# A hybrid decoder layer on 8 cores: the output projection starts among the last gates, and ScalarE copies out half of the folded products

### Which function is being tuned?

```python
def reference(x, mem, ...):                              # x (4, 4096, 2048), mem (4, 256, 2048)
    y = hybrid_mixer(x, w_in, conv_w, ..., w_pool, w_out)  # pooling | Griffin RG-LRU, then @ w_out
    x = layer_norm(ALPHA * x + y, ln1_g, ln1_b)
    y = memory_cross_attention(x, mem, w_q, w_k, w_v, w_o)
    x = layer_norm(ALPHA * x + y, ln2_g, ln2_b)
    y = jnp.square(jax.nn.relu(x @ w_ff1)) @ w_ff2         # hidden 8192
    return layer_norm(ALPHA * x + y, ln3_g, ln3_b)

def hybrid_mixer(x, ...):
    u_pool, u_lru, u_gate = split(x @ w_in)                # 1024 channels each
    y_pool = multiscale_pool(u_pool, w_pool, ...)          # 4 groups, windows 2/4/8/16, a linear map each
    h = rg_lru(causal_depthwise_conv(u_lru), w_a, w_x)     # gates by head, then a scan over the tokens
    return concat(y_pool, h * gelu(u_gate)) @ w_out
```

### What was edited?

ScalarE copies the odd groups of the folded products, VectorE the even ones, with a semaphore each. In the last step of each pass the first 12 of 16 steps of the contraction of two tiles of the output projection (tiles 0 and 3, of four) are issued around the gates and pooling maps; `out_first` then does tiles 2 and 1 and the last four steps of all. In the recurrent steps of pass 1 the second gate comes one quarter of a projection later. Moment sums come one group later behind the output projections and in attention; a transposition stands at k = 14 instead of 13, and the third group of attention's output goes to another PSUM bank.

```diff
+def out_order(p):
+    ys = [8 + head(p, i) for i in range(24 - 16 * p - 8, 24 - 16 * p)]
+    return [6, 7, 4, 5, 2, 3] + ys[:6] + [0, 1] + ys[6:]
+def wo_bank(h, c):
+    return 4 + 2 * h if c == 2 else c % 4
...
+def kv_count(t, u):
+    return (kv_units(t) + u) // 2 + 1
...
-            def proj4(p, order, chunk):
-                slots = []
-                for i in range(4):
+            def mixed(p, k):
+                if k < 8:
+                    e.wait_ge(a_py, 16 * p + 4 * (3 - k // 2) + 4)
+                else:
+                    e.wait_ge(d_y, NPRE + 8 * p + (JORD.index(k - 8) if p == 0 else k - 8) + 1)
+            def out_part(p, i, n0, n1):
+                if n0 == 0:
+                    block("out", p, i // 2)
                     ready(i)
-                    if i % 2 == 0:
-                        slots.append(block("out", p, i // 2))
-                for k in order:
-                    chunk(k)
+                for n in range(n0, n1):
+                    k = out_order(p)[n]
+                    mixed(p, k)
+                    for tt in range(2):
+                        o = k * BW + (i % 2) * 128
+                        ins = e.matmul(bank(2 * i + tt), lhsT=ring[:, RING["out", p, i // 2][0], o:o + 128],
+                                       rhs=tb[:, k, tt * 512:(tt + 1) * 512], start=(n == 0), stop=(n == KC - 1))
+                        if n == KC - 1:
+                            ins.then_inc(m_out, 1)
+            def last_step(p, i):
+                _, base, _ = chain(p)
+                out_part(p, 0, 0, 12)
+                e.wait_ge(a_bq, base + i + 1)
+                ready(2)
+                lru_gate(wa, 2, base + i, head(p, i), m_ga, a_ta)
+                out_part(p, 3, 0, 4)
+                lru_gate(wx, pd_gx(p, i), base + i, head(p, i), m_gx, a_ti)
+                out_part(p, 3, 4, 8)
+                pool_linear(p, 3, 0)
+                pool_linear(p, 3, 1)
+                out_part(p, 3, 8, 12)
+                pool_linear(p, 3, 2)
+                pool_linear(p, 3, 3)
+            def out_first(p):
+                out_part(p, 2, 0, 12)
+                out_part(p, 1, 0, 12)
+                for n in range(12, KC):
                     for i in range(4):
-                        for tt in range(2):
-                            o = k * BW + (i % 2) * 128
-                            ins = e.matmul(bank(2 * i + tt), lhsT=ring[:, slots[i // 2], o:o + 128],
-                                           rhs=tb[:, k, tt * 512:(tt + 1) * 512], start=(k == order[0]),
-                                           stop=(k == order[-1]))
-                            if k == order[-1]:
-                                ins.then_inc(m_out, 1)
+                        out_part(p, i, n, n + 1)
                 for n in range(8):
...
                 elif i < 4:
-                    e.wait_ge(d_kv, kv_units(8 * h) + 4)
+                    e.wait_ge(d_kv, kv_count(8 * h + 1, 0))
+                    e.wait_ge(a_kv, kv_count(8 * h + 1, 1))
                     for r in range(2):
...
                 else:
-                    e.wait_ge(d_kv, kv_units(8 * h + 4) + 4)
+                    e.wait_ge(d_kv, kv_count(8 * h + 5, 0))
+                    e.wait_ge(a_kv, kv_count(8 * h + 5, 1))
                     for d in range(4):
...
                 ins.then_inc(m_kv, 1)
-                release_bank(2 + b, d_kv, kv_units(t) + u + 1)
+                release_bank(2 + b, a_kv if u % 2 else d_kv, kv_count(t, u))
...
                     i = step + 1
+                    if i == n - 1:
+                        for t, u in kv[4:]:
+                            kv_group(t, u)
+                        last_step(p, i)
+                        continue
                     if 0 <= i < n:
...
                                 release(b, a_up, 8 * p + 2 * a + c + 1)
-                            if h == 0 and q == 0 and 0 <= i < n:
+                            if h == 0 and q == p and 0 <= i < n:
                                 lru_gate(wx, pd_gx(p, i), base + i, head(p, i), m_gx, a_ti)
...
                     release_bank(n % 4, d_res, r_no(p, li, n + 48 * (li == 2)) + 1)
-                    if due < 16 and PAIRS[li][due][2] <= n - 2:
+                    if due < 16 and PAIRS[li][due][2] <= n - (2 if n <= HLAST[li][0] + 2 else 3):
                         stat(p, li, due)
...
                             between(k)
-                        if i % 4 and k == 13:
+                        if i % 4 and k == 14:
                             turn(i - 1)
...
                         o = k * 512 + (c % 4) * 128
-                        ins = e.matmul(bank(c % 4)[:, lo:lo + n], lhsT=ring[:, s, o:o + 128],
+                        ins = e.matmul(bank(wo_bank(h, c))[:, lo:lo + n], lhsT=ring[:, s, o:o + 128],
                                        rhs=tb[:, k, h * 512 + lo:h * 512 + lo + n], start=(k == 0), stop=(k == 7))
...
                 for c in range(4):
-                    ready_bank(c)
+                    ready_bank(wo_bank(h, c))
                     if c == 3:
...
                     ins.then_inc(m_o, 1)
-                    release_bank(c % 4, d_res, r_no(p, 1, 16 * h + c) + 1)
-                    if c >= 4 and PAIRS[1][due][2] <= 16 * h + c - 3:
+                    release_bank(wo_bank(h, c), d_res, r_no(p, 1, 16 * h + c) + 1)
+                    if c >= 7 and PAIRS[1][due][2] <= 16 * h + c - 4:
                         stat(p, 1, due)
...
                 if p:
-                    between = behind(0, 2, 15, 16)
+                    between = behind(0, 2, 14, 16)
                     for j in range(8):
...
-                def mixed(k):
-                    if k < 8:
-                        e.wait_ge(a_py, 16 * p + 4 * (3 - k // 2) + 4)
-                    else:
-                        e.wait_ge(d_y, NPRE + 8 * p + (JORD.index(k - 8) if p == 0 else k - 8) + 1)
-                ys = [8 + head(p, i) for i in range(24 - 16 * p - 8, 24 - 16 * p)]
-                proj4(p, [6, 7, 4, 5, 2, 3] + ys[:6] + [0, 1] + ys[6:], mixed)
+                out_first(p)
                 out_groups(p, 0, 8, "out", tb, m_out, None)
...
                     e.wait_ge(l_id, 16)
-                attention(p, 0, 0, 15, 16)
+                attention(p, 0, 0, 14, 16)
                 attention(p, 1, 1, 6, 8)
...
                 out_groups(p, 2, 0, "f2", tb, m_f2, (d_sq, f_no(p, 3, 0)))
+            stat(1, 2, 14)
             stat(1, 2, 15)
         def scalar_program(e):
+            def kv_out(groups, i):
+                if i >= len(groups):
+                    return
+                t, u = groups[i]
+                e.wait_ge(m_kv, kv_units(t) + u + 1)
+                b = SB["kv", t, u]
+                if t % 4 < 2:
+                    ins = e.activation(out=kvt(2 * (t % 2) + u, 0, 256), in_=half(b, 0, 256), func=AF.Copy)
+                else:
+                    n = kv_store(t, u)
+                    if n >= NSTG:
+                        e.wait_ge(st_kv[n % NSTG], 16 * (n // NSTG))
+                    ins = e.activation(out=stg(n), in_=half(b, 0, 512), func=AF.Copy)
+                ins.then_inc(a_kv, 1)
...
                 n, base, off = chain(p)
+                groups = []
                 for step in range(-2, n):
+                    last, groups = groups, kv_groups(p, step)
+                    if step + 1 == n:
+                        kv_out(last, 5)
+                        kv_out(last, 7)
+                        last = []
                     ahead = step + 1 - off
...
                                      scale=0.5).then_inc(a_ti, 1)
+                    kv_out(last, 5)
                     if early:
...
                                      scale=col(pp, C_CONVW + 4 * j)).then_inc(a_conv, 1)
+                    kv_out(last, 7)
+                    if ahead < 0:
+                        kv_out(groups, 1)
                     if early:
...
                                          scale=-1.0).then_inc(a_mult, 1)
+                    if ahead < 0:
+                        kv_out(groups, 3)
                     big_out(p, ahead, 0)
...
                     big_out(p, ahead, 1)
+                    if ahead >= 0:
+                        kv_out(groups, 1)
+                        kv_out(groups, 3)
                     if step + 2 < n:
...
-                if i >= len(groups):
+                if i >= len(groups) or i % 2:
                     return
...
                 n = kv_store(t, u)
-                e.wait_ge(d_kv, kv_units(t) + u + 1)
+                e.wait_ge(a_kv if u % 2 else d_kv, kv_count(t, u))
                 if i < 4:
...
                     dst = ms[2 * (t % 2) + u // 2, :, k:k + 2, h * 256:(h + 1) * 256]

```

(4 more changed lines are left out.)

### What does the profiler show before the change?

One profiled execution on the slowest core, in us unless ns is written; L12 is line 12 of the kernel. 1 busy time (PEld: TensorE's weight loads), 2 busy tenths in 40 slices (PEclk: granted clock), 3 DMA queues, 4 the chain that ended last, 5 costly groups with the idle time before them and its releaser, 6 DMA issues.

```text
span 3077.7 us, 36866 instructions; the slowest of 8 cores (3063.8 to 3077.7 us)
## 1 busy us (share of the span) xinstructions
PE 2906.3 (94%) x13952; PEld 1345.1 (44%) x13952; DVE 1251.8 (41%) x1703; ACT 913.1 (30%) x1102; POOL 138.0 (4%) x253
## 2 busy tenths in 40 slices
PE   5889997998999999999999998989999999999995
PEld 2545553444444444444444443444444444444442
DVE  2775664487611111111126485577411111111137
ACT  3774353176510100100113374365400100100114
POOL 1100000000000000000000000000000000000000
PEclk9999998999999999999999999999999999999998
DMA  9998777423363444444338743315454445444422
GB/s 153 153 174 143 131 138 125 143 77 106 70 112 70 82 72 79 77 75 81 70 69 151 156 77 101 119 69 118 67 83 76 79 72 82 71 81 75 76 42 110
DMA packets 75851, 300.41 MB, mean 98 GB/s; under 512 B 10784, under 2 KB 26272, under 8 KB 46752
## 3 DMA queue, kind: packets, MB, share of 16 engines
q0 software_dynamic: 48400, 255.97, 47.0%
q1 hardware_dynamic: 27280, 42.08, 4.3%
HBM read 503.64 MB, written 25.17 MB: 172 GB/s over the span
## 4 chain that ended last, share of the span: by engine, by line
PE 78%; DVE 9%; issue 5%; ACT 4%; DMA 2%; DVEq 0%; POOL 0%; ACTq 0%; POOLq 0%; SPq 0%
PE pd L461 47%; PE pd L494 13%; PE pd L449 9%; PE pd L701 2%; DVE G L1213 2%; PE pd L478 2%; PE pd L522 1%; DVE xf L1098 1%; DMA xb<-xpT 1%; PE pd L692 1%; DVE xf L1072 1%; ACT xf L908 1%; ACT tb L931 1%; DMA ring<-w_ff 1%; DMA ns<-G 1%
## 5 line engine op out<-in xcount | busy, mean ns | idle before, releaser
L461 PE MATMUL pd<-xb,ring 128*128 128x512 bf16 x3584 | 775.2, 379 | 0.1
L461 PE MATMUL pd<-tb,ring 128*128 128x512 bf16 x3072 | 664.0, 379 | 0.0
L960 ACT ACTIVATE G<-pd 128x1024 f32<-128x1024 f32 (+1 forms) x152 | 134.7, 887 | 1353.7 <-PE pd L461 1275.6
L461 PEld LDWEIGHTS pd<-xb,ring 128*128 128x128 bf16 x3584 | 350.6, 98 | 422.9 <-issue 0.4
L461 PEld LDWEIGHTS pd<-tb,ring 128*128 128x128 bf16 x3072 | 300.6, 98 | 362.5
L1274 DVE TENSOR_TENSOR tb<-G 128x1024 bf16<-128x1024 f32 (+1 forms) x152 | 160.5, 1057 | 677.6 <-ACT G L960 677.6
L494 PE MATMUL pd<-tb,ring 128*128 128x512 bf16 x1792 | 398.1, 380 | 4.8 <-DMA ring<-w_ff 4.8
L449 PE MATMUL pd<-xb,ring 128*128 128x512 bf16 x1536 | 361.7, 388 | 30.4 <-DMA ring<-w_in 21.1
L1161 DVE TENSOR_TENSOR xf<-xf,pd 128x512 f32<-128x512 f32 (+1 forms) x128 | 122.1, 954 | 468.9 <-PE pd L461 359.4
L494 PEld LDWEIGHTS pd<-tb,ring 128*128 128x128 bf16 x1792 | 174.6, 98 | 217.2 <-issue 8.7
L449 PEld LDWEIGHTS pd<-xb,ring 128*128 128x128 bf16 x1536 | 152.2, 100 | 213.6 <-issue 48.4
(11 more groups left out here) (116 smaller groups left out, 1845.1 us busy)
## 6 DMA issues: line engine op xcount, KB each, us to landing
ring<-w_ff POOLq DMA_DIRECT2D x128, 1024.0 KB, 9.7
ring<-w_in POOLq DMA_DIRECT2D x26, 1024.0 KB, 11.3
ring<-w_out POOLq DMA_DIRECT2D x16, 1024.0 KB, 11.5
xf<-xT SPq DMA_DIRECT2D x32, 512.0 KB, 12.6
ring<-ns POOLq DMA_DIRECT2D x16, 1024.0 KB, 5.1
outT<-xf SPq DMA_DIRECT2D x64, 256.0 KB, 6.7
ring<-w_k POOLq DMA_DIRECT2D x8, 1024.0 KB, 13.8
ring<-w_q POOLq DMA_DIRECT2D x8, 1024.0 KB, 14.0
```

Of the source, the lines that this page charges most:

```text
L461: ins = e.matmul(PD[b][:, tt * 512:(tt + 1) * 512], lhsT=ring[:, s, k * BW + off:k * BW + off + 128], rhs=src[:, k, tt * 512:(tt + 1) * 51 ...
L960: e.activation(out=out, in_=b, func=AF.Relu).then_inc(a_relu, 1)
```

### What were the times without the change?

| | |
|---|---|
| median of 3 runs | 3082.47 us |
| profiled execution, time and span | 3079.28 us, 3077.7 us |
| spans of the 8 cores | 3063.8 to 3077.7 us |
| TensorE (PE) busy | 2906.3 us, 94% |
| VectorE (DVE) busy | 1251.8 us, 41% |
| ScalarE (ACT) busy | 913.1 us, 30% |
| largest matmul group (L461, 128x512) | 3584 in 775.2 us, so 0.216 us each |
| 500 to 560 us: PE busy, granted clock | 43.54 us, 0.83 |
| 100 to 200 us: PE, DVE, ACT busy, DMA share | 87.79, 76.00, 72.11 us, 0.99 |
| last 78 us: PE busy | 44.14 us |

### What did the forecast say?

TensorE, busy for 94% of the span, was taken as the bound; gains of 13, 13, 10, 9 and 11 us sum to 56 us, cut by about a fifth to 44 us, giving 3038 us, range 3012 to 3063 us.

### Did it help?

Slower: a run takes 1.9% more time than it did.

The kernel took 3141.31 us (median of 4 executions, 3135.75 to 3142.7) against 3082.18 us: slower by 1.9%, ratio 1.0191, interval [1.0179, 1.0203]. In some executions of these kernels the cores of one die show a lower TensorE clock; the ratios and all times further down leave such executions and such cores out.

What follows compares the result with a forecast made beforehand.

Steps and rivals of the forecast that it cites:

- I count half of these waits, 13 us: Folded products: TensorE waits 15.5 + 10.9 us for VectorE's copies; moving half the copies to ScalarE wins 13 us.
- The other side: Strongest way to slower: in-order ScalarE stands at 48 copies, delaying gates and convolutions; 65 us added, 45 won elsewhere, 3100 us.
- The early output projection: End of each pass's steps: 40 of 128 matmuls fill pass 0's wait, 13 us sooner; pass 1's shorter hole, 10 us.
- moment sums, bank and second gate, 20 us: Moment sums' waits for squares: 9 us won by one group more lead; other bank and pass 1's later second gate: 11 us.

### Why was the prediction wrong?

**The main cause.** The change made the kernel 59 us slower (3141.31 against 3082.18 us) because ScalarE, which runs in order, was given copies of products that TensorE had yet to compute, in front of the convolution, the Exp and the bf16 copy that TensorE's next gates and VectorE wait for. With all copies put back on VectorE the kernel took 3074 us, with the copies alone added to the kernel before 3154 us, and with the same 48 copies left on ScalarE but moved behind those activations, except two in the last step, 3083 us. So it was the place in ScalarE's order, and for the most part not the work. Run by run the 59 us add up: the copies on ScalarE +67 us (3141 against 3074), the early output projection +8 us (3074 against 3066), the rest of the change -16 us (3066 against 3082).

**The step that failed: "I count half of these waits, 13 us".** The forecast took the copies as work to be shared: VectorE some 30 us less, TensorE's waits for copies halved, and in the sum no cost for ScalarE's own waits. VectorE's busy time did fall (by 25.6 us), but those waits stayed (15.7 and 16.4 us after, 15.5 and 10.9 us before): VectorE's copies stand in its order among convolutions, and its wait for ScalarE's part of them grew from 103.6 to 168.2 us. In place of 13 us won, the copies on ScalarE cost 69.9 us in pass 0's recurrent steps and first projection (612.5 us, and 542.6 us with the copies put back). What must be asked of a moved instruction is when its operand exists: at one copy ScalarE idled 10.43 us until TensorE had computed the group.

**The other side was named, and its gains were priced wrong.** The forecast had this very way to a slower kernel: 65 us lost at the copies, 45 us won elsewhere, 3100 us, a time outside its own range of 3012 to 3063 us. The loss came near that, 69.9 us, but by luck: it took two thirds of a microsecond of waiting for each copy, while ScalarE waited 191.3 us at 43 of them, 4.4 us on average, and TensorE lost only part of that. What missed were the gains to be set against it: with the copies back on VectorE all the rest of the change won 8 us (3073.7 against 3081.4 us), not 45. The sign of the change was wrong, and the profile before gave a warning: ScalarE was busy for 72% of the window read, and TensorE waited 8.3 us for one of its activations.

**The clock took a third.** Of 65.1 us that 20 recurrent steps lost on one core, 44.3 us are TensorE's idle time and 20.8 us the same matmuls at a lower granted clock. TensorE in the kernel after (start, us, line, what; in brackets its idle time before):

```profile
102.45 1.01 PE L617 MATMUL pd<-B,wa 128*128 128x512 bf16 x2 [3.91 <-ACT B L942]
103.26 1.06 PE L617 MATMUL pd<-B,wx 128*128 128x512 bf16 x2
104.11 3.62 PE L465 MATMUL pd<-xb,ring 128*128 128x512 bf16 x8
107.53 1.16 PE L574 MATMUL pd<-G,ring 128*128 128x256 bf16 x8
108.52 1.89 PE L465 MATMUL pd<-xb,ring 128*128 128x512 bf16 x8
```

From 85.00 to 98.50 us, with TensorE busy for 12.80 of 13.50 us, the granted clock is 1.00, the level of 2.4 GHz. Behind the wait of 3.91 us it is 0.50 from 103.30 to 107.50 us, the level of 1.2 GHz, and eight matmuls (L465) take 3.62 us; at full clock they take 1.89 us (108.52 us; 1.00 from 108.50 to 119.30 us). The sum counted no such cost for a wait.

**The early output projection: "13 us" and "10 us".** The forecast let part of the first output projection run among the last gates, so that it ends 13 us sooner in pass 0 and 10 us in pass 1. Its end did come sooner, by less: without the copies on ScalarE, the early start shortened the stage that ends with it by 5.3 us in pass 0 (547.9 to 542.6 us, mean of the cores) and 9.1 us in pass 1 (1260.7 to 1251.6 us). But the stretch from there to attention became 10.4 and 9.9 us longer (90.8 to 101.2 and 90.7 to 100.6 us): the residual needs x, whose buffers hold the recurrent state until the last scan, and the loads were no longer hidden by the projection. The chain of waits with copies on VectorE and the early start (core 6; start, us, what):

```profile
543.93 1.24 DVE tb L1144
...
545.30 0.33 SPq L1495
...
546.62 21.01 DMA xf<-xT
```

The last scan's product (L1144) ends at 545.2 us, only then is x asked for, and a load lands 21.01 us later. The last 8 matmuls of the projection need the same product, start at 545.30 us and take 3.07 us, so nothing is left to hide the loads. In the kernel before (core 5), x was asked for hardly sooner, from 543.14 us on, but the projection still ran until 557.75 us. With the early start undone the kernel was faster (3066 against 3074 us); with the early start kept and the first three blocks of x loaded before the last scans it took 3051 us and TensorE's waits of 11.0 us on the residual were gone. What the sooner loads would be worth without the early start was not tested; with it undone, only 1.5 us of such waits are left there. The sum had no term for what the projection had been hiding.

**What was right: moment sums, bank and second gate, 20 us.** With neither the copies moved nor the projection started early, these alone made the kernel 16 us faster (3066 against 3082 us): the stretch from the first projection to attention fell from 94.5 and 94.4 us to 90.8 and 90.7 us, and the stage between the two projections, with its share of the second gate, from 1267.1 to 1260.7 us. Their shares were not separated.

### What carries over to other kernels?

Before an operation is moved to an engine with idle time, find the moment at which its operand exists and put it in that engine's order behind everything that can run before then; the busy share does not show this. The Trainium skill, "Perfetto Trace Analysis", section "Optimizing Scalar/DVE Operations", says that moving work from a saturated VectorE to ScalarE may make sense. Here VectorE was not saturated: it was busy for 65% of 20 recurrent steps (263.00 of 405.91 us), and the move made them longer. And when a stage is started sooner, list what ran in its shadow: here the x loads, which cost back about 10 us a pass.

### What was not expected of the hardware?

The x loads, 512 KB each, took 23.4 us from issue to landing (median) in the kernel after and 12.6 us before. In the kernel after they ran beside two loads of w_out that took 18.8 us, issued at 615.49 and 617.11 us, just behind the first x load at 613.08 us; before, the two were issued at 557.43 us and later, when all x loads had been issued. That these loads slowed them, and so made part of the 10 us a pass, was not tested. A single wait of 3.91 us was followed by some 5 us of TensorE at half its clock (granted clock 0.50 from 102.45 to 107.50 us), so that this wait cost more than its length.
